# Hybrid encoder layer on eight cores: the pooling map folded into w_out, and a new order of work around feed-forward groups 1, 4 and 5

## The chip, the cores and the metric

The kernel runs on the 8 cores of one Trainium2 chip, one program on every core, with no traffic between cores. Each core has a matrix engine (TensorE, PE in the rows; PEld is its weight load), a vector engine (VectorE, DVE), an activation engine (ScalarE, ACT), GpSimd (POOL) and SyncE (SP), which only issues transfers. The metric is the device time of the slowest core in microseconds; less is better.

## The reference

One layer of an encoder, for one prompt of 2048 rows and 64 sample rows per core, model width 1024:

```python
z = rmsnorm(x) @ w_in                    # q (512) | k (128) | v (128) | u (512)
a = window attention(q, k, v)            # 64-row chunks, 192 keys, sinks, relative bias
for g, w in enumerate((2, 4, 8, 16)):    # pooling, 128 channels per group
    diff = (trailing_sum_w(u_g) / count - u_g)
    m_g = (diff @ w_pool[g]) * scale_g
x = x + rmsnorm(concat(a, m) @ w_out)
x = x + rmsnorm(swiglu(rmsnorm(x)))      # w_gate, w_up: 1024 x 2816, w_down: 2816 x 1024
x = x + sigmoid(x @ w_ple_gate) * (p @ w_ple)
```

The outputs are x, the last keys and values, and the last 15 rows of u.

## The kernel before

Rows are handled in 17 tiles: 0 to 15 of 128 prompt rows, 16 of the 64 sample rows. Each engine has its own program, written out by hand in one order; engines meet at semaphores, and an instruction that waits holds up everything behind it on its engine.

**Attention phase.** A loop over 41 steps n. Attention item a (64 queries) has its scores made in step n = a, its exponents (`exps`) on ScalarE in the same step, its probabilities transposed (`p_transposes`) in step a + 2 and multiplied by V (`p_times_v`) in step a + 3, whose result `o_copy` brings to aT. A slot is 256 rows, two tiles, four steps. In each slot the input projections (`proj`) of the next slot are made; GpSimd forms the window sums and VectorE writes the differences to dT (`window_diff`). `pool_map(s)` multiplies dT by the four 128x128 blocks of w_pool (already scaled, in wpl), and `pool_copy(s)` brings the products to plT. `w_out_rows(t)` multiplies aT and plT of a tile by w_out (tile wo, eight blocks of 128 rows: four for attention, four for pooling) in steps 6, 8, 10 and so on. Results are in the eight PSUM banks; `ring` hands out banks 3 to 7, after 25 uses 3 to 5 alone, and `rows_ring` banks 6 and 7.

**Feed-forward.** The tiles go in six groups, (0,1,2), (3,4,5), (6,7,8), (9,10,11), (12,13), (14,15,16); their widths are 384, 384, 384, 384, 256 and 320 columns. For each of 22 chunks c, `gate_up(g, c)` makes a gate and an up product of 8 matmuls each in two banks, (0,1) for even c and (2,3) for odd c; `silu` on ScalarE reads the gate into sg, `times_up` on VectorE multiplies by the up product into actT. Then `down` runs per tile. Chunks 0 to 15 of group 0 are made inside the last attention steps (times `GU_AT`). While group g runs, the last stage of group g - 1 (`ple_rows`, `ple_tanh`, `ple_add`) is done between its chunks.

The norm of a tile ahead of the feed-forward: load of x from memory into xn[0] (`x1_load`, on SyncE for tiles 4 and 5, on GpSimd for the others), `row_squares` on ScalarE, `norm_rows` on GpSimd into hb, then a transposing transfer issued by SyncE into hT2 (tiles 3 to 15; it waits for the last up product of the group before) or transposes on TensorE (tiles 0 to 2 and 16), then `norm_cols` on VectorE, which scales it in hT2. xn[0] is one buffer: the load of tile t waits for `norm_rows` of the tile before. The chunks after which `row_squares` stands are `next_at`: 17 in group 0, 15 and 18 in the others, the third tile after the last chunk.

The parts of SyncE's order that the text speaks of, between the attention phase and group 1:

```python
sp.wait_ge(d_pn, 34)
sp.dma_start(out=gb[:], ...g_ffn_post...).then_inc(ld_gb[1], 16)   # 512 KB
sp.wait_ge(st_kv, 16 * 9)
x1_load(4)
xs_load(0); xs_load(1)                                             # 512 KB each
norm_transposes(3)
x1_load(5)
norm_transposes(4); norm_transposes(5)
```

Of the kernel before, what the change touches and what calls it, by code (L numbers as in the profile page):

```python
# [93 lines left out]
def build_program():  # L94
# [59 lines left out]
    dT = sb("dT", [128, 4, 320], BF16)  # L154
# [21 lines left out]
    plT = [sb("plT0", [128, 4, 256], BF16), sb("plT1", [128, 4, 320], BF16)]  # L176
# [131 lines left out]
    def down_order(g):  # L308

        tiles, after = GROUPS[g], list(GROUPS[g + 1] if g < 5 else ())  # L310
# [15 lines left out]

    def stat(kind, n):
# [11 lines left out]
    ring = itertools.chain((3, 4, 5, 6, 7) * 5, itertools.cycle((3, 4, 5)))  # L339
# [4 lines left out]
    PL = [((0, 1), (2, 3)) if s < 7 else ((0,), (1,), (2,), (3,)) for s in range(8)]  # L344
    N_pl = numbered((s, gs) for s in range(8) for gs in PL[s])
# [9 lines left out]
    with contextlib.ExitStack() as stack:  # L355
# [9 lines left out]
        ld_wpl = sem("ld_wpl"); ld_wo = sem("ld_wo"); ld_wpg = sem("ld_wpg"); ld_wpe = sem("ld_wpe")  # L365
# [25 lines left out]
        g_step = sem("g_step"); d_fix = sem("d_fix"); d_dm = sem("d_dm"); d_dt = sem("d_dt"); d_uc = sem("d_uc"); a_pl = sem("a_pl")  # L391
# [26 lines left out]
        def hb_read(n):  # L418

            if n - 17 in N2_DMA:  # L420
                return hT_landed(n - 17)
            key = ("n1", n) if n < 17 else ("n2", n - 17)
            return full[P.bank(key)], P.filled(key)
# [4 lines left out]
        def tensor(pe):  # L428
            def norm_transposes(kind, t, bank):
                n = t if kind == "n1" else 17 + t  # L430
                rows = rows_of(t)
                for s, v in P.take((kind, t), bank, (d_hT[kind], t + 1)):
                    pe.wait_ge(s, v)
# [70 lines left out]
            def pool_map(s):  # L504
                n = slot_len(s)
                pe.wait_ge(d_dt, N_dt[WINDOWS[s][-1], 3])
                if s == 0:
                    pe.wait_ge(d_wpl, 1)
                for gs in PL[s]:
                    bank = next(ring)  # L510
                    for sm, v in P.take(("pl", s, gs), bank, (a_pl, N_pl[s, gs])):
                        pe.wait_ge(sm, v)
                    for j, gi in enumerate(gs):
                        m = pe.matmul(PF[bank][:, j * n:(j + 1) * n], wpl[:, gi, :], dT[:, gi, 0:n], start=True, stop=True)
                    m.then_inc(full[bank], 1)
# [83 lines left out]
            def w_out_rows(t):  # L599
# [4 lines left out]
                pe.wait_ge(a_pl, N_pl[s, PL[s][-1]])  # L604
                pe.wait_ge(a_o, 2 * t + 2 if t < 16 else NITEM)
                for hf in range(2):
# [3 lines left out]
                    for j in range(8):  # L610
                        src = aT[s % 2] if j < 4 else plT[s % 2]
# [3 lines left out]
            def gate_up(g, c):  # L615
                n = GN[g]
                if g == 0 and c < EARLY:
# [147 lines left out]
            for n in range(STEPS):  # L765
# [9 lines left out]
                if 0 <= n - LAG - 1 < NITEM:  # L775
                    p_times_v(n - LAG - 1)
                if i < 7:
# [7 lines left out]
                if rows_first:  # L785
                    w_out_rows(WO_AT[n])
                if 0 <= n - LAG < NITEM:
                    p_transposes(n - LAG)
                if 1 <= i < 9 and cc == 0:
                    pool_map(i - 1)  # L790
# [8 lines left out]
                if i < 7:  # L799
                    for z in z_of(i + 1, *((), (1, 2), (), (7, 8))[cc]):  # L800
                        proj(i + 1, z)
                    if cc in (1, 3):
                        v_rows(2 * i + 2 + cc // 2)
                for c in GU_AT.get(n, ((), ()))[1]:
# [7 lines left out]
            for g in range(6):  # L812
                for c in range(EARLY if g == 0 else 0, NFC):
                    gate_up(g, c)
                    if c in PT_AT[g] and PT_AT[g][c] >= DMA_T:
# [33 lines left out]
        def scalar(act):  # L849
# [3 lines left out]
            def row_squares(kind, t):  # L853
                rows = rows_of(t)
                n = t if kind == "n1" else 17 + t
                c = stat(kind, t)
# [6 lines left out]
                else:  # L863
                    src = xn[0]
                    act.wait_ge(*((ld_x1, 16 * (X1_SP.index(t) + 1)) if t in X1_SP else (ld_x1g, 16 * (t - 3 - len([u for u in X1_SP if u < t]) + 1))))
# [62 lines left out]
            def pool_copy(s):  # L928
                n = slot_len(s)
                for gs in PL[s]:  # L930
                    key = ("pl", s, gs)
                    full_of(key)
                    act.activation(out=plT[s % 2][:, gs[0]:gs[-1] + 1, 0:n], in_=PF[P.bank(key)][:, 0:len(gs) * n].rearrange("p (g t) -> p g t", t=n),
                                   func=AF.Copy).then_inc(a_pl, 1)
# [87 lines left out]
            def ple_tanh(t):  # L1022
                rows = rows_of(t)
                full_of(("pg", t, 0)); full_of(("pg", t, 1))
                if t == 14:
                    full_of(("n2", 16))
                if t > 14:
# [25 lines left out]
            for n in range(STEPS):  # L1053
                i, cc = n // 4, n % 4
                if 0 <= n - LAG - 1 < NITEM:
                    o_copy(n - LAG - 1)
                if i < 7:
# [9 lines left out]
                if 1 <= i < 9 and cc == 0:  # L1067
                    pool_copy(i - 1)
# [12 lines left out]
                if i < 7 and cc in (1, 3):  # L1081
                    v_copy(2 * i + 2 + cc // 2)
                if n == 27:
# [49 lines left out]
        def vector(dve):  # L1133
# [3 lines left out]
            def norm_cols(kind, t):  # L1137
                rows = rows_of(t)
                key = (kind, t)
                if kind == "n2" and t in N2_DMA:  # L1140
                    a = 128 * GROUPS[[g for g in range(6) if t in GROUPS[g]][0]].index(t)
                    dve.wait_ge(*hT_landed(t))
                    dve.tensor_tensor(out=hT2[:, :, a:a + 128], in0=hT2[:, :, a:a + 128],
# [64 lines left out]
            def window_diff(w, gi):  # L1208
                s, p = w
                win = ((winA, winB) if p == 0 else winS)[gi % 2]  # L1210
                dve.wait_ge(g_step, N_step[w, gi])
                if p == 1:
# [594 lines left out]
```

## Time and profile before

| | us |
|---|---|
| median of 3 runs | 810.45 (809.85 to 811.3) |
| profiled execution, own time | 814.87 |
| its span on the slowest core (core 3) | 813.1 |
| spans of the eight cores | 802.9 to 813.1 |
| TensorE busy | 771.6 (95%) |
| VectorE, ScalarE, GpSimd busy | 341.8, 288.0, 212.5 |

The span runs from the first to the last instruction of a core; the own time has 1.8 us more around it. Busy times of TensorE overlap at their ends, since matmuls are pipelined, so the distance between two starts tells what a group of matmuls costs when they run back to back. Idle time in square brackets stands ahead of the instruction that ended it, with what released it.

### The profile page before, as it was taken

The numbers are of one execution on the slowest core, as the hardware profiler recorded it, in microseconds if no ns is written. First come the engines' busy times: TensorE is split into PE (matmuls) and PEld (weight loads), VectorE is DVE, ScalarE is ACT, GpSimd is POOL, SyncE is SP. The second block draws the span as 40 slices with busy tenths as digits, with TensorE's granted clock in tenths as the row PEclk, the third lists the DMA queues.
The fourth block names the chain that finished last, engine by engine and source line by source line (L and its number), as shares of the span: only waits on it lengthen the run. The fifth ranks groups of instructions, "written<-read, shape, count | busy, mean of one in ns | idle before, by whom it ended". The sixth has DMA issues, their size and how long they took to land.

```text
span 813.1 us, 12960 instructions; the slowest of 8 cores (802.9 to 813.1 us)
## 1 busy us (share of the span) xinstructions
PE 771.6 (95%) x5020; PEld 462.8 (57%) x5020; DVE 341.8 (42%) x751; ACT 288.0 (35%) x736; POOL 212.5 (26%) x280
## 2 busy tenths in 40 slices
PE   4879999999999999999999999999999999899997
PEld 3657667666555554555545555455555775466643
DVE  3474788677764421522332331333213332332125
ACT  2275778777542231222212222122221231122133
POOL 2274676665721124100320013000111003200010
PEclk9888999999999999999999999999999999999999
DMA  9895539329799997924520234103330245122001
GB/s 194 199 172 110 134 103 196 112 78 177 133 208 193 177 179 138 181 49 105 131 53 17 71 98 104 43 17 98 97 83 1 43 106 127 16 62 55 1 2 64
DMA packets 68221, 83.86 MB, mean 103 GB/s; under 512 B 36344, under 2 KB 50042, under 8 KB 68161
## 3 DMA queue, kind: packets, MB, share of 16 engines
q0 software_dynamic: 21808, 32.02, 25.2%
q1 hardware_dynamic: 45729, 50.28, 21.8%
q10 hardware_dynamic: 624, 0.75, 0.4%
q8 instruction: 40, 0.66, 0.3%
q14 instruction: 20, 0.16, 0.1%
HBM read 83.34 MB, written 17.66 MB: 124 GB/s over the span
## 4 chain that ended last, share of the span: by engine, by line
PE 63%; DMA 5%; DVE 2%; POOL 2%; issue 1%; ACT 1%; SPq 0%; ACTq 0%; POOLq 0%; DVEq 0%
PE PS L630 17%; PE PS L637 17%; PE PS L653 17%; PE PS L728 6%; DMA xn<-sc_x 3%; PE PS L612 3%; PE PS L718 2%; POOL hb L1534 1%; DMA hT<-hb 1%; DMA y_p<-xn 1%; DMA pT<-pbf 0%; DVE PS L1345 0%; ACT hb L868 0%; POOL stats L1481 0%; DMA x2T<-x2b 0%
## 5 line engine op out<-in xcount | busy, mean ns | idle before, releaser
L630 PE MATMUL PS<-hT,wg 128*128 128x384 bf16 (+2 forms) x1056 | 179.3, 313 | 4.0 <-ACT sg L963 2.0
L637 PE MATMUL PS<-hT,wu 128*128 128x384 bf16 (+2 forms) x1056 | 179.2, 313 | 0.8 <-DVE actT L1299 0.8
L630 PEld LDWEIGHTS PS<-hT,wg 128*128 128x128 bf16 x1056 | 102.3, 98 | 61.5 <-issue 2.9
L637 PEld LDWEIGHTS PS<-hT,wu 128*128 128x128 bf16 x1056 | 103.2, 98 | 55.2 <-DVE actT L1299 1.0
L1299 DVE TENSOR_TENSOR actT<-PS,sg 128x384 bf16<-128x384 f32 (+2 forms) x116 | 60.2, 519 | 153.5 <-PE PS L637 142.8
L963 ACT ACTIVATE sg<-PS 128x384 f32<-128x384 f32 (+2 forms) x116 | 53.0, 457 | 149.5 <-PE PS L630 119.0
L1478 POOL TENSOR_SCALAR stats<-stats 128x1 f32<-128x1 f32 (+1 forms) x50 | 12.8, 256 | 239.0 <-ACT hb L868 101.8
L1522 POOL TENSOR_TENSOR Pn<-Sb,stats 128x768 bf16<-128x768 f32 (+3 forms) x36 | 47.3, 1315 | 75.3 <-DVE stats L1258 65.9
L451 PE MATMUL PS<-hT,wA 128*128 128x256 bf16 (+1 forms) x504 | 66.7, 288 | 0.0
L653 PE MATMUL PS<-wd_b,actT 128*128 128x512 bf16 (+1 forms) x272 | 64.6, 381 | 0.0
L653 PE MATMUL PS<-wd_c,actT 128*128 128x512 bf16 (+1 forms) x272 | 63.4, 379 | 0.0
L941 ACT ACTIVATE Sb<-Sb,stats 128x193 f32<-128x193 f32 (+3 forms) x132 | 57.7, 444 | 14.6 <-DVE stats L1244 11.5
L1549 POOL DMA_DIRECT2D pbf<-p_p x16 | 9.0, 565 | 203.9 <-DMA pT<-pbf 203.9
L1308 DVE SCALAR_TENSOR_TENSOR PS<-PS,stats,gb 128x1024 f32<-128x1024 f32 x16 | 20.7, 1291 | 92.8 <-POOL stats L1481 92.8
L728 PE MATMUL PS<-wpg,x2T 128*128 128x512 bf16 x256 | 57.9, 379 | 0.3 <-DMA x2T<-x2b 0.3
L451 PEld LDWEIGHTS PS<-hT,wA 128*128 128x128 bf16 x504 | 50.8, 102 | 9.2 <-issue 0.2
L653 PE MATMUL PS<-wd_a,actT 128*128 128x512 bf16 (+1 forms) x204 | 50.9, 387 | 0.0
L973 ACT ACTIVATE x2b<-PS 128x1024 bf16<-128x1024 f32 x14 | 14.3, 1023 | 94.0 <-PE PS L653 83.3
L1345 DVE SCALAR_TENSOR_TENSOR PS<-sig_x,PS 128x1024 f32<-128x1024 f32 x14 | 17.2, 1230 | 69.1 <-ACT sig_x L1029 69.1
L653 PEld LDWEIGHTS PS<-wd_b,actT 128*128 128x128 bf16 (+1 forms) x272 | 27.0, 99 | 32.4 <-issue 1.1
L653 PEld LDWEIGHTS PS<-wd_c,actT 128*128 128x128 bf16 (+1 forms) x272 | 26.8, 99 | 31.9
L728 PEld LDWEIGHTS PS<-wpg,x2T 128*128 128x128 bf16 x256 | 24.9, 98 | 30.9 <-DMA x2T<-x2b 1.2
(179 smaller groups left out, 983.4 us busy)
## 6 DMA issues: line engine op xcount, KB each, us to landing
xn<-sc_x SPq DMA_DIRECT2D x13, 512.0 KB, 3.7
xn<-sc_x POOLq DMA_DIRECT2D x11, 512.0 KB, 4.5
y_p<-xn SPq DMA_DIRECT2D x11, 512.0 KB, 2.6
xe<-x_p SPq DMA_DIRECT2D x8, 512.0 KB, 6.3
xn<-x_p SPq DMA_DIRECT2D x8, 512.0 KB, 7.4
wg<-w_gate POOLq DMA_DIRECT2D x4, 1024.0 KB, 13.1
wu<-w_up POOLq DMA_DIRECT2D x4, 1024.0 KB, 19.0
sc_x<-xe SPq DMA_DIRECT2D x8, 512.0 KB, 5.7
```

Source lines behind the costliest of these rows:

```text
L451: m = pe.matmul(PF[bank][:, j * n:(j + 1) * n], wA[:, k, wc:wc + 128], hT[s % 2][:, k, 0:n], start=(k == 0), stop=(k == 7))
L612: m = pe.matmul(PF[bank][0:b_ - a, :], src[:, j % 4, a:b_], wo[:, j, hf * 512:(hf + 1) * 512], start=(j == 0), stop=(j == 7))
L630: m = pe.matmul(PF[gbank][:, 0:n], wg[blk][:, k, cc:cc + 128], hT2[:, k, 0:n], start=(k == 0), stop=(k == 7))
L637: m = pe.matmul(PF[ubank][:, 0:n], wu[blk][:, k, cc:cc + 128], hT2[:, k, 0:n], start=(k == 0), stop=(k == 7))
L653: m = pe.matmul(PF[bank + hf][0:rows, :], actT[:, c, j * 128:j * 128 + rows], wd(c)[:, hf * 512:(hf + 1) * 512], start=(c == 0), stop=(c = ...
L728: m = pe.matmul(PF[4 + hf][0:rows, :], x2T[:, k, 0:rows], wpg[:, k, hf * 512:(hf + 1) * 512], start=(k == 0), stop=(k == 7))
L941: act.activation(out=Sb[a % 2][:, pi, 0:1 + nk], in_=Sb[a % 2][:, pi, 0:1 + nk], func=AF.Exp, bias=stats[:, c0 + pi:c0 + pi + 1], scale=1. ...
L963: act.activation(out=sg[:, 0:GN[g]], in_=PF[b][:, 0:GN[g]], func=AF.Silu).then_inc(a_sg, 1)
L1299: dve.tensor_tensor(out=actT[:, c, 0:n], in0=PF[P.bank(uk)][:, 0:n], in1=sg[:, 0:n], op=ALU.mult).then_inc(d_act, 1)
L1308: dve.scalar_tensor_tensor(out=pq[0:rows, :], in0=pq[0:rows, :], scalar=stats[0:rows, c + 4:c + 5], in1=gb[0:rows, :], op0=ALU.mult, op1=A ...
L1345: dve.scalar_tensor_tensor(out=PQ[3][0:rows, :], in0=sig(t)[0:rows, :], scalar=1.0, in1=PQ[3][0:rows, :], op0=ALU.add, op1=ALU.mult).then_ ...
L1522: pool.tensor_tensor(out=Pn[a % 2][:, 0:np_, k0:k0 + nk], in0=Sb[a % 2][:, 0:np_, 1:1 + nk], in1=stats[:, c0 + 8:c0 + 8 + np_].unsqueeze(2 ...
```

## The change

There are three parts.

**Folding.** `pool_map`, `pool_copy` and plT go. Instead, in step 4 TensorE transposes the four blocks of w_pool and ScalarE copies them to wplT; in steps 5 and 6 four `fold` products (two matmuls of 512 columns each) multiply each pooling block of w_out by w_pool, and `fold_copy` writes the result over that block of wo. From then on w_out_rows reads dT itself, which gets two buffers in the place of plT. The load of wo is split in two, the pooling rows first. When `w_out_rows` stands first in a step, `p_transposes` moves in front of its last four matmuls. `ring` drops banks 6 and 7 after 20 uses.

**Step 5.** `exps(5)` comes ahead of the copy of the cache keys (ck) on ScalarE.

**Groups.** The norm of tile 3 moves into steps 37 and 38; its transposing transfer goes to x2T right after the attention phase, and `norm_cols` scales it from there to hT2 after the last up product of group 0. In group 0, `row_squares` after chunk 17 is now that of tile 4. In group 4, gate and up share one bank, c % 4. Tile 16 is normed ahead of 14 and 15, in group 4 itself: squares of 16, 14, 15 after chunks 4, 10 and 16, TensorE's transposes of tile 16 after chunk 10, and the loads of p placed between the norms.

```diff
-    plT = [sb("plT0", [128, 4, 256], BF16), sb("plT1", [128, 4, 320], BF16)]
+    dT = [sb("dT0", [128, 4, 256], BF16), sb("dT1", [128, 4, 320], BF16)]
...
+    N2_ORDER = tuple(range(14)) + (16, 14, 15)
...
-    ring = itertools.chain((3, 4, 5, 6, 7) * 5, itertools.cycle((3, 4, 5)))
+    ring = itertools.chain((3, 4, 5, 6, 7) * 4, itertools.cycle((3, 4, 5)))
...
+            def fold(gi):
+                if gi == 0:
+                    pe.wait_ge(a_wplT, 1)
+                    pe.wait_ge(ld_wop, 16)
+                for hf in range(2):
+                    bank = next(rows_ring)
+                    for sm, v in P.take(("fold", gi, hf), bank, (a_fold, gi + 1)):
                         pe.wait_ge(sm, v)
+                    pe.matmul(PF[bank], wplT[:, gi, :], wo[:, 4 + gi, hf * 512:(hf + 1) * 512], start=True, stop=True).then_inc(full[bank], 1)
...
                     for j in range(8):
-                        src = aT[s % 2] if j < 4 else plT[s % 2]
+                        if item is not None and (hf, j) == (1, 4):
+                            p_transposes(item)
+                        if (t, hf, j) == (0, 0, 4):
+                            pe.wait_ge(a_fold, 4)
+                        src = aT[s % 2] if j < 4 else dT[s % 2]
...
             def gate_up(g, c):
                 n = GN[g]
+                if g == 4:
+                    bank = c % 4
+                    for s, v in P.take(("g", g, c), bank, (d_act, act_done(g, c))):
+                        pe.wait_ge(s, v)
+                    P.place["u", g, c] = P.place["g", g, c]
+                    for w, c0 in ((wg, 0), (wu, 256)):
+                        ...
+                    m.then_inc(full[bank], 1)
+                    return
...
+            def fold_copy(gi):
+                full_of(("fold", gi, 0)); full_of(("fold", gi, 1))
+                act.activation(out=wo[:, 4 + gi, :], in_=PQ[3], func=AF.Copy).then_inc(a_fold, 1)
...
# ScalarE, attention steps
                 if 0 <= n - LAG - 1 < NITEM:
                     o_copy(n - LAG - 1)
+                if n == 6:
+                    fold_copy(2)
...
+                if n < NITEM:
+                    exps(n)
                 if n == 5:
                     full_of(("ck",))
...
-                if n < NITEM:
-                    exps(n)
-                if 1 <= i < 9 and cc == 0:
-                    pool_copy(i - 1)
+                if n == 4:
+                    wplT_copy()
+                if n in (5, 6):
+                    fold_copy(3 * n - 15)
...
+                if n == 5:
+                    fold_copy(1)
...
+                if n == 37:
+                    row_squares("n2", 3)
             for g in range(6):
-                after = GROUPS[g + 1] if g < 5 else ()
-                next_at = (17,) if g == 0 else (15, 18)
+                after = ((4, 5), GROUPS[2], GROUPS[3], GROUPS[4], (16, 14, 15), ())[g]
+                next_at = (17,) if g == 0 else (4, 10, 16) if g == 4 else (15, 18)
...
# GpSimd
-                    pool.dma_start(out=wo[:], in_=w_out.rearrange("(k p) c -> p k c", p=128)).then_inc(ld_wo, 16)
+                    pool.dma_start(out=wo[:, 4:8, :], in_=wov[:, 4:8, :]).then_inc(ld_wop, 16)
+                    pool.dma_start(out=wo[:, 0:4, :], in_=wov[:, 0:4, :]).then_inc(ld_wo, 16)
...
                 if n == 36 + LAG:
+                    norm_rows("n2", 3)
                     full_of(("O", 35))
                     load_down(1)
...
# SyncE
+                if t == 3:
+                    sp.wait_ge(d_x1, 34)
+                else:
+                    last = ("u", g - 1, NFC - 1)
+                    sp.wait_ge(full[P.bank(last)], P.filled(last))
+                sp.dma_start(out=x2T[:] if t == 3 else hT2[:, :, a:a + 128], in_=hb[n % 2][:], transpose=True).then_inc(ld_hT[t % 2], 16)
```

## Rows read from the trace of the kernel before

**Rows 1.** Windows: stretch, its length, busy us of PE, PEld, DVE, ACT, POOL, clock

```profile
80.00:100.00 20.00, 19.77 (x179) 13.63 (x178) 16.19 (x49) 15.51 (x52) 13.07 (x13) 1.00 0.69 146
```

**Rows 2.** Timeline of TensorE in group 4: start, us, instructions, idle before

```profile
632.20 1.05 PE L637 MATMUL PS<-hT,wu 128*128 128x256 bf16 x8 [0.76 <-DVE actT L1299]
...
648.49 1.05 PE L630 MATMUL PS<-hT,wg 128*128 128x256 bf16 x8 [0.44 <-ACT sg L963]
...
671.37 1.02 PE L718 MATMUL PS<-wpe,pT 128*128 128x512 bf16 x4 [0.31 <-DMA pT<-pbf]
...
680.53 1.05 PE L630 MATMUL PS<-hT,wg 128*128 128x256 bf16 x8 [1.13 <-ACT sg L963]
...
694.58 0.42 PE L436 MATMUL PS<-ident,hb 64*128 64x64 bf16 x8 [2.63 <-POOL hb L1534]
```

**Rows 3.** Chain that ended last, in group 4: start, us, instructions

```profile
682.45 9.06 PE PS L653 x42
...
695.00 11.21 PE PS L653 x44
```

**Rows 4.** Windows: the stretch after the transposes of tile 16

```profile
696.00:698.00 2.00, 2.00 (x6) 0.71 (x5) 1.97 (x3) 0.00 (x0) 0.00 (x0) 0.50 0.01 4
```

**Rows 5.** Timeline of ScalarE in group 4: squares of tiles 15 and 16

```profile
679.05 1.06 ACT L868 ACTIVATE hb<-xn 128x1024 bf16<-128x1024 f32 x1 [2.03 <-DMA xn<-sc_x]
...
690.35 1.06 ACT L868 ACTIVATE hb<-xn 64x1024 bf16<-64x1024 f32 x1 [8.01 <-DMA xn<-sc_x]
```

**Rows 6.** Timeline between group 0 and group 1

```profile
327.15 1.24 DVE L1143 TENSOR_TENSOR hT<-hT,gcol 128x1024 bf16<-128x1024 bf16 x1 [8.76 <-DMA hT<-hb]
...
331.00 1.46 PE L630 MATMUL PS<-hT,wg 128*128 128x384 bf16 x8 [2.01 <-DVE xn L1312]
```

**Rows 7.** Timeline in chunks 17 to 20 of group 0

```profile
287.33 0.57 SPq L1725 DMA_DIRECT2D gb<-g_ffn_post  x1
...
289.22 1.05 ACT L868 ACTIVATE hb<-xn 128x1024 bf16<-128x1024 f32 x1
...
295.14 1.46 PE L630 MATMUL PS<-hT,wg 128*128 128x384 bf16 x8
```

**Rows 8.** DMA issues in the same stretch: KB each, us to landing

```profile
gb<-g_ffn_post SPq DMA_DIRECT2D x1, 512.0 KB, 7.5
```

**Rows 9.** Chain in the same stretch: the load of tile 4

```profile
293.39 8.99 DMA xn<-sc_x
```

**Rows 10.** Timeline of TensorE in step 28: a pooling map and what follows

```profile
207.24 0.60 PE L514 MATMUL PS<-dT,wpl 128*128 128x256 bf16 x4
207.68 0.61 PE L436 MATMUL PS<-ident,hb 128*128 128x128 bf16 x8
```

**Rows 11.** Timeline of step 6: TensorE, then ScalarE

```profile
70.61 0.34 PE L530 MATMUL PS<-kT,qT 64*128 64x192 bf16 x4
...
71.33 1.04 PE L451 MATMUL PS<-hT,wA 128*128 128x256 bf16 x8
...
73.24 1.03 PE L612 MATMUL PS<-wo,aT 128*128 128x512 bf16 x4
...
71.90 0.38 ACT L947 ACTIVATE aT<-PS 128x256 bf16<-128x256 f32 x1
...
72.68 0.45 ACT L941 ACTIVATE Sb<-Sb,stats 128x193 f32<-128x193 f32 x1
```

**Rows 12.** Timeline of step 21: TensorE behind ScalarE

```profile
159.67 0.40 PE L548 MATMUL PS<-ident,Pn 128*128 128x128 bf16 x4 [1.72 <-ACT aT L947]
...
155.03 1.08 ACT L933 ACTIVATE plT<-PS 128x512 bf16<-128x512 f32 x2 [1.32 <-PE PS L514]
```

**Rows 13.** Timeline of steps 1 and 5: GpSimd, then TensorE

```profile
41.56 0.99 POOL L1573 DMA_DIRECT2D wo<-w_out  x1
...
61.16 5.06 PE L589 MATMUL PS<-identf,spx 15*128 15x15 f32 x32
```

**Rows 14.** DMA issues in steps 0 to 6: KB each, us to landing

```profile
wo<-w_out POOLq DMA_DIRECT2D x1, 2048.0 KB, 21.8
```

More of the change, by code:

```diff
@@ L308, in down_order @@
     def down_order(g):
-        tiles, after = GROUPS[g], list(GROUPS[g + 1] if g < 5 else ())
+        tiles, after = GROUPS[g], [t for t in (GROUPS[g + 1] if g < 5 else ()) if t != 16]
         out = []
@@ L429, in norm_transposes @@
             def norm_transposes(kind, t, bank):
-                n = t if kind == "n1" else 17 + t
+                n = place_of(kind, t)
                 rows = rows_of(t)
-                for s, v in P.take((kind, t), bank, (d_hT[kind], t + 1)):
+                for s, v in P.take((kind, t), bank, (d_hT[kind], turn(kind, t) + 1)):
                     pe.wait_ge(s, v)
@@ L502, in last_u_rows, with wpl_transposes @@
                 m.then_inc(full[bank], 1)
[L504 to L511, printed above, removed]
+            def wpl_transposes():
+                bank = next(ring)
+                for sm, v in P.take(("wplT",), bank, (a_wplT, 1)):
+                    pe.wait_ge(sm, v)
+                pe.wait_ge(d_wpl, 1)
+                for gi in range(4):
+                    m = pe.transpose(PSB[bank][:, gi * 128:(gi + 1) * 128], wpl[:, gi, :], ident[:])
+                m.then_inc(full[bank], 1)
[6 more added lines that the diff above has]
+                    for sm, v in P.take(("fold", gi, hf), bank, (a_fold, gi + 1)):
                         pe.wait_ge(sm, v)
-                    for j, gi in enumerate(gs):
-                        m = pe.matmul(PF[bank][:, j * n:(j + 1) * n], wpl[:, gi, :], dT[:, gi, 0:n], start=True, stop=True)
-                    m.then_inc(full[bank], 1)
+                    pe.matmul(PF[bank], wplT[:, gi, :], wo[:, 4 + gi, hf * 512:(hf + 1) * 512], start=True, stop=True).then_inc(full[bank], 1)
             def scores(a):
@@ L616, in gate_up @@
                 n = GN[g]
+                if g == 4:
[3 more added lines that the diff above has]
+                    P.place["u", g, c] = P.place["g", g, c]
+                    if c == 0:
+                        pe.wait_ge(d_hT["n2"], GROUPS[g][-1] + 1)
+                    for w, c0 in ((wg, 0), (wu, 256)):
+                        blk = min(c // 4, 4)
+                        cc = (c - 4 * blk) * 128
+                        for k in range(8):
+                            m = pe.matmul(PF[bank][:, c0:c0 + 256], w[blk][:, k, cc:cc + 128], hT2[:, k, 0:256], start=(k == 0), stop=(k == 7))
+                    m.then_inc(full[bank], 1)
+                    return
                 if g == 0 and c < EARLY:
@@ L1441, in vector @@
                     times_up(g, c)
+                    if g == 4 and c == 10:
+                        norm_cols("n2", 16)
                     if c in PT_AT[g] and PT_AT[g][c] >= DMA_T:
@@ L1609, in gpsimd @@
                 before = GROUPS[g - 1] if g > 0 else ()
-                after = GROUPS[g + 1] if g < 5 else ()
-                for t in before:
-                    p_load(t + 2)
-                for t in after:
+                after = ((4, 5), GROUPS[2], GROUPS[3], GROUPS[4], (16, 14, 15), ())[g]
+                if g != 4:
+                    for t in before:
+                        p_load(t + 2)
+                for j, t in enumerate(after):
+                    if g == 4:
+                        p_load(before[j] + 2)
                     norm_rows("n2", t)
-                    if t < 16 and t + 1 not in X1_SP:
-                        x1_load(t + 1)
+                    if t != 15:
+                        u = N2_ORDER[N2_ORDER.index(t) + 1]
+                        if u not in X1_SP:
+                            x1_load(u)
                     if t == 5:
```

99 lines of the change are left out of this document (56 added, 43 removed).

## The prediction

> **What bounds the kernel now.** I read the cores first; the slowest, core 3, is the one profiled. Then the windows: from step 7 on TensorE is busy for 19.77 of 20 us at full clock, with ScalarE and VectorE at 15 to 16 [rows 1]. The kernel is a TensorE program with a few holes. A product that goes away saves its time on TensorE, a hole that closes saves its length, and work moved to another engine counts only where TensorE then waits for it. So I went through TensorE's timeline for holes that the change touches and asked at each new wait who is late.
>
> In group 4 the reader sees four kinds of holes [rows 2]: 0.76 us for VectorE at the start, 0.44 twice (after chunks 8 and 14; one is shown) and 1.13 at chunk 21 for ScalarE, 0.31 for a transfer, and 2.63 for the norm of tile 16 between the two `down` tiles. Between groups 0 and 1 there is one of 2.01 [rows 6]. In step 21 there is one of 1.72 [rows 12].
>
> **Group 4.** With gate and up in one bank and four banks in turn, a chunk may be four chunks late before TensorE waits, instead of two. A chunk costs 1.75 us here (eight matmuls of 256 columns start 0.87 apart from the next eight, twice the 0.44 that four take [rows 10]), so the slack is 7 us. What holds up ScalarE and VectorE is `ple_tanh` with the cast behind it, 3 to 4 us, and the squares of tile 15 waiting 2.03 us for their load [rows 5]; this is inside the slack. Removed: 0.76 + 0.44 + 0.44 + 1.13 = 2.8 us. The norm of tile 16 comes some 30 us earlier, ahead of the tiles whose loads of p wait for transposes, so the 2.63 go; its eight transposes (0.42) only move. They use bank 6 between `ple_rows` 9 and 10, and their scaling must be done when `ple_rows(10)` wants the bank, two chunks later: 3.9 us for some 2 us of work.
>
> That hole also cost clock. Behind it the granted clock is 0.50, the lower of the two levels, 1.2 GHz [rows 4], and the chain has 44 matmuls in 11.21 us where 42 took 9.06 just before [rows 3]; 44 would take 9.49, so 1.7 us are lost and come back. One hole grows: the transfer for `ple_rows(11)` hangs on the end of `ple_rows(10)`, not on the chunks, so when the 0.44 between them goes, its 0.31 grows to about 0.9. Group 4 together: 2.8 + 2.6 + 1.7 - 0.6 = **6.5 us saved**; bounds 5 and 7.1.
>
> **Between groups 0 and 1.** TensorE waits for `ffn_norm(0)`, which frees bank 0. VectorE could not do it earlier, as `norm_cols(5)` stands ahead and waited 8.76 us for the transposed tile 5 [rows 6]. With tile 3 normed in steps 37 and 38, tiles 4 and 5 follow earlier and that transfer is done before TensorE leaves `down`. **2.0 us saved**, bound 0 if tile 5 is still late.
>
> **The new wait in group 0.** This is the step that speaks against the change. `row_squares` after chunk 17 was that of tile 3, whose load had long landed; now it is that of tile 4. Its load is issued by SyncE, and it stands behind the last store of the attention phase and behind gb, issued at 287.33 [rows 7]. So it cannot be issued before about 287.9, whatever GpSimd has done by then. ScalarE comes to these squares at 289.22 [rows 7], and behind them in its order are silu(18) to silu(21). TensorE has two chunks in hand: it wants bank 0 back from silu(18) at 295.14 [rows 7]. For no wait the load must land by 293.4, within 5.5 us. The nearest rows, under the same weight loads: gb took 7.5 us from its issue [rows 8], and the load of tile 4, issued when gb was nearly through, took 8.99 [rows 9]. Lower bound of landing: 287.9 + 9.0 = 296.9. Upper bound: gb first, to 294.8, and then what the load of tile 4 took from there before, to 302.4. I take 300, near the middle. Then squares 1.15, silu 0.5 and 0.1 between them: bank 0 is free at 301.8, **6.7 us late** (3.6 to 9.1). A hole of this size is longer than the 2.63 that brought the clock down, so I add the same 1.7: **8.4 us lost**, bounds 3.6 and 10.8. Behind this TensorE `down` starts later, so nothing else in this stretch is late: wd_b and wd_c have slack, and tile 5 lands during `down`.
>
> The Trainium skill (DMA: Bandwidth & Descriptors, Queues, rings and completion order) says that each of the 16 engines goes round between the queues and takes the descriptors of one ring in order. By it the load queues behind gb and the landing is at the upper end, 302.4, which would make the whole change 2.4 us worse than my sum.
>
> **Folding, what goes.** Four products of 256 columns take 0.44 us of TensorE [rows 10]. Slot 0 has its map in step 4, where TensorE waits for VectorE anyway: nothing. Slots 1 to 6: 6 x 0.44 = 2.6; slot 7 with 320 columns 0.55. Sum 3.2 us. ScalarE loses two copies per slot, 1.08 us with 1.32 of waiting ahead in step 20 [rows 12]. Behind them are the squares and the `o_copy` for which TensorE waits 1.72 in step 21; I take 1.5 of it as saved (0 to 1.7). **4.7 us saved**, bounds 3.2 and 5.4.
>
> **Folding, what comes.** The transposes of w_pool take the map's place in step 4, in its hole. The eight fold products of 512 columns cost 9.06 / 42 = 0.216 each [rows 3], 1.7 us. The load of w_out is issued at 41.56, and all of it took 21.8 us [rows 13, 14]; its pooling half now comes first, by my estimate at 52.5, and fold(0) at 61.16, where the first products of `sample_caches` started [rows 13], so I count no wait. All folds share banks 6 and 7, so each waits for the ScalarE copy of the one before. A copy is 1024 wide; two copies of 512 took 1.08 [rows 12], I take 1.05.
>
> fold(1) stands behind v_rows(4); its copy comes after the V copy, which ended when `o_copy(3)` started at 71.90 [rows 11]; fold(0) has moved this by 0.4 to 72.3, so copy(1) ends at 73.4. TensorE is ready for fold(2) at 71.33 [rows 11] + 0.86 for two folds = 72.2: wait 1.3. Then `w_out_rows(0)` needs bank 6 from copy(3). ScalarE's order from fold(2) on, at 73.5: the two products 0.43, copy(2) 1.05, the query copy 0.3, exps(6), four of 0.45 [rows 11], and copy(3) 1.05: 78.1. TensorE needs 0.86 for two folds and the 1.91 between 71.33 and 73.24 [rows 11] and is there at 76.2: wait 1.9. From here TensorE is the bound [rows 1], so this isn't caught up: 1.7 + 1.3 + 1.9 = **4.9 us lost**; bounds 1.7 if the copies are never late, 6.6 if the clock falls once more. `exps(5)` ahead of the key copy makes the exponents earlier, but TensorE is busy throughout: 0. The transposes moved into `w_out_rows` and the ring of three banks: 0, each bank's last reader is long done.
>
> **Sum.** Own time 814.87 - 6.5 - 2.0 + 8.4 - 4.7 + 4.9 = 815.0. The profiled execution is 4.4 us above the median; the difference of +0.1 goes on the median: 810.45 + 0.1 = **810.5 us**. The change neither gains nor loses: two holes close and two open.
>
> **The rivals.** (a) The load of tile 4 lands in time. It needs 5.5 us or less; in its favour is only that gb and it would be alone on SyncE's queue, against it the 7.5 and 8.99. Then 8.4 less: 802.1. Chance 0.15. (b) The fold copies are not late: ScalarE gets ahead since exps(5) no longer waits behind the keys. Then 3.2 less: 807.3. For it speaks that ScalarE sat idle before the key copy; against it that copy(1) is tied to V rows which TensorE makes just then. 0.15. (c) The other side: SyncE's ring is served strictly in order, landing at 302.4. This costs 2.4 more, 812.9; with the clock falling behind the two waits of step 6 too, 1.7 more, 814.6. It is slower from a landing at 301.5 on. 0.25. (d) The pooling part gives only its products, since the hole of step 21 has another cause as well, and tile 5 is still late: 1.5 + 2.0 more, 814.0. 0.05. The forecast, no such step off by more than 2 us in sum: 0.40, its own range 808.3 to 812.7.
>
> **How the numbers follow.** 0.2% is 1.6 us, about what a measurement of this kernel can tell from no change. Faster: (a), (b) and a seventh of the forecast's case, 0.36; slower: (c), (d) and a tenth of it, 0.34; same: the rest, 0.30. The range leaves out half of (a) and the far end of (c): 803.5 to 814.5.
>
> **What would show it.** Group 0: `row_squares` in chunk 17 waits for DMA xn, and one L630 has an idle of some 6 us ahead, released by ScalarE; lower clock behind. Between groups 0 and 1: no hole. Group 4: no hole above 1 us, `down` of both tiles back to back in 19 us. Step 6: idle of 1.3 before fold(2) and 1.9 before the first w_out product, both released by the copy into wo. L514 is gone, and the step from 155 to 160 has no 1.7. The prediction is wrong if the load of tile 4 lands within 5.5 us of its issue, or if ScalarE's holes in steps 5 and 6 swallow the copies.

## The result and the profile after

The changed kernel takes 817.07 us (median of 4 executions) beside 810.66 for the kernel before on the same chip; the ratio is 1.0065, with a 95% interval of 1.0045 to 1.0085. It is slower by 0.45 to 0.85%, outside my 803.5 to 814.5. I had said 810.5, no change. (One of the four executions, at 896 us, was disturbed on one half of the chip; such executions are left out of every ratio and of every mean over the cores.)

Before predicting I had looked at the spans of the eight cores, but had read the holes on the slowest alone. So I start with all eight. Their spans, after and then before:

```profile
core 2: 813.7 us, clock 0.982
core 3: 807.4 us, clock 0.992
...
core 6: 814.6 us, clock 0.981
core 7: 815.4 us, clock 0.983
```

```profile
core 0: 802.9 us, clock 0.995
core 1: 806.4 us, clock 0.993
...
core 3: 813.1 us, clock 0.984
```

The profiled core is 7 after and was 3 before, and cores of one program differ by 8 to 10 us. So the stages are compared below as means over the eight cores. The columns are the kernels before and after and two of the experiments, one with the folding alone and one with the group changes alone, one profiled execution of each; in us:

| stretch | before | after | fold alone | groups alone |
|---|---|---|---|---|
| step 3 to step 7 | 30.0 | 34.9 | 34.9 | 30.5 |
| step 7 to chunk 16 of group 0 | 208.3 | 202.0 | 202.2 | 208.6 |
| chunk 16 to the first `down` | 15.65 | 24.5 | 15.65 | 24.7 |
| `down` of group 0 to group 1 | 29.3 | 28.4 | 29.6 | 28.4 |
| groups 1 to 3 | 295.9 | 295.9 | 296.1 | 295.9 |
| group 4 | 76.6 | 74.3 | 79.3 | 71.4 |
| group 5 to the end | 106.9 | 106.4 | 107.1 | 106.8 |

Four of the experiments below have the group 4 of the changed kernel untouched, and it takes 74.7 to 75.1 in them where it is 74.3 here, so a difference below 1 us in that row says little.

Now the rows that answer to those of before. Group 0, core 7 after, first the timeline of SyncE and ScalarE, then that of TensorE, then the clock (columns as in [rows 1]):

```profile
287.40 0.57 SPq L1796 DMA_DIRECT2D gb<-g_ffn_post  x1
288.08 0.81 SPq L1719 DMA_DIRECT2D xn<-sc_x  x1
...
300.92 1.06 ACT L910 ACTIVATE hb<-xn 128x1024 bf16<-128x1024 f32 x1 [11.53 <-DMA xn<-sc_x]
...
302.50 2.74 PE L664 MATMUL PS<-hT,wg 128*128 128x384 bf16 x8 [7.14 <-ACT sg L1005]
...
302.00:304.00 2.00, 1.50 (x5) 0.74 (x6) 0.90 (x2) 0.94 (x3) 1.67 (x3) 0.50 1.03 173
```

The load is issued right behind gb, lands at about 300.9, and TensorE stands for 7.14 us (4.5 to 7.5 on the eight cores, 6.4 on their mean); behind it the clock is at 0.50. In [rows 7] the squares there had no wait. The boundary to group 1 has no hole any more, where [rows 6] had 2.01.

Step 6 of core 7, TensorE and ScalarE, and the clock behind it (columns as in [rows 1]):

```profile
72.82 0.61 PE L530 MATMUL PS<-wo,wplT 128*128 128x512 bf16 x2 [0.41 <-ACT wo L976]
...
77.62 1.38 PE L631 MATMUL PS<-wo,aT 128*128 128x512 bf16 x4 [1.97 <-DVE dT L1273]
78.79 1.91 PE L631 MATMUL PS<-wo,dT 128*128 128x512 bf16 x4
...
76.47 1.01 ACT L976 ACTIVATE wo<-PS 128x1024 bf16<-128x1024 f32 x1
...
78.00:80.00 2.00, 2.00 (x6) 0.70 (x5) 0.00 (x0) 0.00 (x0) 1.22 (x1) 0.54 1.16 154
```

The 1.97 is put down to VectorE's dT, but TensorE starts when the copy that began at 76.47 ends: that copy frees bank 6. The same four products took 1.03 in [rows 11]; here 1.38 and 1.91, as the clock has fallen to 0.54. The 0.41 ahead of fold(2) is not typical: on five cores it is 1.11, as on core 0:

```profile
69.75 0.60 PE L530 MATMUL PS<-wo,wplT 128*128 128x512 bf16 x2 [1.11 <-ACT wo L976]
```

In step 21 the 1.72 of [rows 12] is 0.42:

```profile
161.99 0.40 PE L563 MATMUL PS<-ident,Pn 128*128 128x128 bf16 x4 [0.42 <-ACT aT L989]
```

Group 4 on TensorE, its only holes, and behind them the chain through both `down` tiles:

```profile
663.21 1.02 PE L752 MATMUL PS<-wpe,pT 128*128 128x512 bf16 x4 [1.34 <-DMA pT<-pbf]
...
680.18 1.02 PE L752 MATMUL PS<-wpe,pT 128*128 128x512 bf16 x4 [1.82 <-DMA pT<-pbf]
```

```profile
690.14 17.91 PE PS L687 x83
```

All of [rows 2] has gone and the products of `down` run 0.216 apart (17.91 / 83), as 9.06 / 42 in [rows 3]. But two holes are new. SyncE shows why: the transpose of p stands behind the load of xn, and that waits until the store of y has landed.

```profile
654.62 0.34 SPq L1755 DMA_DIRECT2D y_p<-xn  x1
659.04 0.33 SPq L1727 DMA_DIRECT2D xn<-sc_x  x1
659.46 1.15 SPq L1746 DMA_TRANSPOSE pT<-pbf  x1
```

### The profile page after: what moved, and what is told of

Read it like the earlier page. It is cut to its first block, busy times and chain, and to the rows that moved or that the text cites. A ratio compares the mean times of both kernels' runs of the same rounds, so it can differ in the third digit from the quotient of the medians.

```text
span 815.4 us, 12887 instructions; the slowest of 8 cores (807.4 to 815.4 us)
## 1 busy us (share of the span) xinstructions
PE 769.5 (94%) x5000; PEld 460.3 (56%) x5000; DVE 343.9 (42%) x751; ACT 284.6 (35%) x723; POOL 212.0 (26%) x281
## 4 chain that ended last, share of the span: by engine, by line
PE 76%; DMA 4%; POOL 3%; ACT 3%; issue 2%; DVE 2%; SPq 0%; POOLq 0%; ACTq 0%; DVEq 0%
PE PS L687 20%; PE PS L664 17%; PE PS L671 16%; PE PS L762 7%; PE PS L631 6%; PE PS L458 3%; PE PS L648 2%; PE PS L752 2%; DMA xn<-sc_x 2%; DMA y_p<-xn 1%; POOL Pn L1581 1%; PE PS L588 1%; ACT Sb L983 1%; PE PS L563 1%; POOL stats L1540 0%
## 5 line engine op out<-in xcount | busy, mean ns | idle before, releaser
L664 PE MATMUL PS<-hT,wg 128*128 128x384 bf16 (+1 forms) x880 | 157.6, 322 | 7.1 <-ACT sg L1005 7.1
L671 PE MATMUL PS<-hT,wu 128*128 128x384 bf16 (+1 forms) x880 | 157.2, 322 | 0.0
L664 PEld LDWEIGHTS PS<-hT,wg 128*128 128x128 bf16 x880 | 85.7, 98 | 61.6 <-ACT sg L1005 7.5
L671 PEld LDWEIGHTS PS<-hT,wu 128*128 128x128 bf16 x880 | 86.5, 98 | 53.0 <-issue 1.2
L1299 DVE CUSTOM_DVE_ANT_0 Sb<-PS,bias 128x193 f32<-128x193 f32 x120 | 35.3, 349 | 17.0 <-PE PS L545 17.0
```

Source lines behind the costliest of these rows:

```text
L664: m = pe.matmul(PF[gbank][:, 0:n], wg[blk][:, k, cc:cc + 128], hT2[:, k, 0:n], start=(k == 0), stop=(k == 7))
L671: m = pe.matmul(PF[ubank][:, 0:n], wu[blk][:, k, cc:cc + 128], hT2[:, k, 0:n], start=(k == 0), stop=(k == 7))
L1299: dve.tensor_tensor_reduce(out=sb_[:, pi, 0:1 + nk], in0=src, in1=add, scale=-1.0, scalar=3.0e38, op0=ALU.add, op1=ALU.min, accum_out=stat ...
```

## The experiments

Twelve kernels. Their times stand beside the kernel before, timed on the same chip in the same hour (811.7 to 812.7). The mean over cores is 806.4 to 806.6 before, 811.3 after the change.

**The changed kernel taken apart.** First the folding with the new order of step 5 (`gate_up`, the order of tiles and their squares as before).

> The kernel before with the folding and the step 5 order alone, the feed-forward groups as before. From the stages of the two profiles, mean over the eight cores: steps 3 to 7 4.9 us longer (in the slowest cores 6.1, since three of eight cores ran both the step 5 stretch in 16.4 us and the first w_out rows in 5.2), then 6.4 us shorter up to w_out of tile 16, nothing after that. Theory (the parts of the change do not act on each other): mean of the cores 1.5 us shorter than before, slowest core level with before, 810 to 812. Rival (the new holes ahead of the last-stage products in group 4 come from the fold, which moves the instruction fetches of TensorE against the stores): group 4 is longer than before here too, by up to 3 us, 813 to 814.

813.7 us, ratio 1.0021 (1.0003 to 1.0039); mean of the cores 808.0, 1.4 longer than before. The forecast for the first two stretches held, and yet it is slower: group 4, whose code is the same, takes 79.3 instead of 76.6. The rival was right that the fold acts on group 4, though not at the place that it named. On all eight cores the hole ahead of tile 16 is now 2.5 to 2.8, where before it was 0 to 1.8 and 2.63 on the profiled core alone; the clock falls behind it. Core 0 of this kernel:

```profile
693.19 0.41 PE L435 MATMUL PS<-ident,hb 64*128 64x64 bf16 x8 [2.77 <-POOL hb L1558]
```

The load of x for tile 16 lands 6.8 to 7.0 us after its issue there, where it was 4.3 to 6.0 before (6.9 on core 3). A fetch of instructions begins 1.0 to 1.4 us behind this issue on every core, and before it began 0.8 to 1.5 us ahead of it. This fits what is shown further down for the stores, but no run isolates it, and core 3 of before had the late load without it. The group changes alone:

> The kernel before with the changes to the feed-forward groups alone, no folding. From the stages of the profiles so far, mean over the cores: the hole in chunks 17 to 20 of group 0 with the clock behind it +8.9, the boundary to group 1 -0.9, step 41 and before 0. Group 4: the changed kernel had 74.3 us there, with 3.0 of it in holes where an instruction fetch falls into a store; the kernel before 76.6. Theory (fetches decide): without the fold the fetches of group 4 lie elsewhere, as TensorE has other instructions ahead, and the store of tile 9 is undisturbed again if they lie at 19 us from the group's start as before the change: group 4 is 71 to 74. Sum +2.4 to +5.4 over the kernel before, 813 to 816. Rival (the group change alone makes the holes ahead of the last-stage products): 74.3 in group 4 as with the fold, 817.

815.2 us, 1.0044 (1.0024 to 1.0065); mean 809.8, 3.3 longer. Group 4 takes 71.4, 5.2 less than before and 2.9 less than with the fold. The theory held: the forecast was 71 to 74, with the fetches at 19 us from the group's start, and they begin at 18.3 to 18.6. 1.4 and 3.3 make 4.7 of the 4.9 that both cost together.

**Group 0: where is the 8.9 from?**

```diff
-                next_at = (17,) if g == 0 else (4, 10, 16) ...
+                next_at = () if g == 0 else (4, 10, 16) ...
```

> The changed kernel with one edit: in group 0 the squares of tile 4 stand after chunk 21, not after chunk 17. Theory (the hole of 7.1 us in chunks 17 to 20 and the lower clock behind it come from these squares alone): the stretch from chunk 16 of group 0 to the first down product, 8.9 us longer after the change on the mean of the cores, goes back by 8.9. But the squares then come some 2 us later than the 300.9 of the changed kernel, and tile 5, whose load hangs on them, is scaled at about 329 while the first post norm of group 0 could be done at 325: a hole of about 3 ahead of group 1. Net 5 to 6 us faster than the changed kernel, 811 to 812. Rival (the squares' wait is not what holds TensorE; the weights or the store of the last attention rows are): the hole stays, 817.

811.15 us, 0.9985 (0.9966 to 1.0004). The stretch is 15.6 to 15.8 on every core again, as before the change: all 8.9 come from these squares. Ahead of group 1 a hole of 1.3 to 2.2 is back on four of the eight cores; the boundary takes 1.0 longer on the mean, less than I had expected.

```diff
+            x1_load(4)
             sp.wait_ge(d_pn, 34)
             sp.dma_start(out=gb[:], ...)
             sp.wait_ge(st_kv, 16 * 9)
-            x1_load(4)
```

> The changed kernel with one edit: on SyncE the load of tile 4 is issued just ahead of gb instead of behind it. Theory (the load lands 10 to 13 us after its issue because 512 KB of gb lie ahead of it on the same queue): alone it takes the 7.5 us that gb took as the first, and is issued 0.7 earlier; it lands at about 295 on the clock of the changed kernel's profile, the hole is 1 to 2 us instead of 7.1, and the clock does not fall. 6 to 7 us faster than the changed kernel, about 810.5. Rival (the weight loads on the other queue make it late, whatever its place): it lands 9 to 10 us after issue, the hole is 3 to 4, 813 to 814.

812.5 us, 1.0016 (0.9988 to 1.0043). The stretch is 17.8 on the mean, 6.7 less than in the changed kernel. The squares begin 7.6 us after the load is issued (mean; 5.1 to 12.1), where behind gb it was 12.1 (10.2 to 13.2). So gb ahead of the load costs it some 4.5 us; the rest, and its spread, is there without gb, while 2 MB of w_down are on the way, issued at the same time. Four cores have no hole there, the worst one has 5.8, and the slowest core decides: the mean fell by 5.8 us, the time by 0.5%.

**Steps 5 and 6: the copies of the fold.** Spread out, two of them between the products of the sample caches:

```diff
+                        fold(b // 2 + 1)      # after b = 1 and b = 3 of sample_caches
...
+                    for gi in (0, 1, 2):      # ScalarE, behind exps(5)
+                        fold_copy(gi)
```

> The changed kernel with the eight fold products spread: fold(0) ahead of the sample caches, fold(1) and fold(2) between their products, fold(3) at the end of step 5; the copies 0 to 2 stand on ScalarE right after the exponents of step 5, where it was idle for 3.7 us, copy 3 after the V copy. Theory (4.5 us of the stretch from step 4 to step 7 are 1.7 of products and the rest waits for the copies and the clock behind them): the waits of 0.4 and 2.0 in step 6 go and the clock stays up, the stretch is 1.5 us longer than before the change instead of 4.5, and the kernel 3 us faster, 814. Rival (the folds delay the sample caches and the query copies behind them): the same 4.5 appear later in steps 6 and 7, 817.

816.7 us, 1.0046 (1.0028 to 1.0063), ahead of the changed kernel by no more than the two intervals allow. The waits of step 6 are gone and the first w_out rows take 3.55 on every core, but steps 3 to 7 take 34.8 instead of 34.9: step 5 has become 4.1 longer. Its windows on core 6 (columns as in [rows 1]):

```profile
60.00:62.00 2.00, 1.90 (x17) 1.80 (x16) 0.31 (x1) 2.00 (x9) 1.44 (x2) 1.00 0.89 307
62.00:64.00 2.00, 1.47 (x5) 0.64 (x5) 0.00 (x0) 0.81 (x2) 0.00 (x0) 0.56 0.09 35
64.00:66.00 2.00, 2.00 (x11) 2.00 (x10) 0.00 (x0) 0.69 (x1) 0.00 (x0) 0.50 0.00 0
...
70.00:72.00 2.00, 2.00 (x12) 1.50 (x11) 0.00 (x0) 0.07 (x1) 1.65 (x2) 0.50 0.03 1
```

The clock is at its lower level, 0.50, for some 10 us from the products of the sample caches on, which have 15 columns each. Folds put there run at 1.2 GHz: a pair takes 1.04 instead of 0.60. The rival, the same time elsewhere, was right, by another way than it said. The Trainium skill (Perfetto Trace Analysis, Matmul Optimizations) says that the matrix engine's power follows its utilization, so that matmuls should run back to back in batches. Batches alone did not keep the clock up here: in the rows at 0.50 TensorE is busy for 2.00 of 2.00 us. Next, one copy moved:

```diff
+                if n == 6:
+                    fold_copy(3)
                 if n < NITEM:
                     exps(n)
...
-                if n in (5, 6):
-                    fold_copy(3 * n - 15)
+                if n == 5:
+                    fold_copy(0)
```

> The changed kernel with one edit: on ScalarE the last fold copy stands ahead of the exponents of step 6 instead of behind them. Theory (the hole ahead of the first w_out product, 2.0 us on the profiled core, is the time of those four exponents, and the clock falls behind it where the sample caches have already run at the lower one): the hole is about 0.7, the first w_out rows take 3.55 us on every core and not 5.2 on three of them; the stretch from step 6 to 7 is 1.3 to 3 us shorter, mean 1.9, the slowest core 3 us faster, 814. Rival (the exponents are then late for the products of step 8): the same time comes back in steps 7 and 8, 817.

815.8 us, 1.0045 (1.0022 to 1.0068). The hole ahead of w_out is 0.82 on the profiled core, the first rows take 3.55 on all cores, and nothing comes back in steps 7 and 8. Step 6 is 1.9 shorter as expected; steps 3 to 7 together gain 1.2, as step 5 had more cores at the long time. The mechanism held; the gain of 0.2% lies inside the intervals.

**Group 4: the two new holes.** First the transpose of p alone ahead of the load that waits (in SyncE's loop, for tiles 10 and 11):

> The changed kernel with one edit: for tiles 10 and 11 SyncE issues the transpose of p ahead of the load of x for tile t + 2, which waits until the store of y has landed. Theory (the new holes of 1.1 and 1.9 us ahead of the last-stage products of tiles 10 and 11 come from this wait, since the store takes 3.7 to 4.6 us where it took 2.7 to 3.3): both holes close, group 4 is 3 us shorter than in the changed kernel, the kernel 3 us faster, 814. Rival (the transposes wait for the load of p, or for the end of the products two tiles before): the holes stay, 817.

820.3 us, 1.0092 (1.0068 to 1.0116), and a miss. The holes of this kernel are one group of products further on:

```profile
666.87 3.63 PE L762 MATMUL PS<-wpg,x2T 128*128 128x512 bf16 x16 [1.63 <-DMA x2T<-x2b]
...
684.38 5.31 PE L762 MATMUL PS<-wpg,x2T 128*128 128x512 bf16 x16 [2.55 <-DMA x2T<-x2b]
```

I had moved one of two transfers past the wait and left the other behind it. On the mean of the cores the holes are 1.9 and 2.3, where they were 1.1 and 1.9, and group 4 takes 76.9; why they became longer, and not only moved, no run shows. Both moved:

```diff
-                    if t < DMA_T:
+                    if t < DMA_T and t not in (10, 11):
                         ple_transposes(t)
...
+                    if t in (9, 10):
+                        ple_transposes(t + 1)
                     xs_load(t + 3)
```

> The changed kernel with one edit: for tiles 10 and 11 SyncE issues both transposes, that of p and that of x, ahead of the load which waits for the store of y. Moving that of p alone moved the hole to the products of x (1.6 and 2.6 us there, for 1.3 and 1.8 before). Theory: with both ahead of the wait, x being cast at the time when the store is issued, neither product waits; the two holes close, group 4 is 3 us shorter, and the kernel 3 us faster, 814. Rival (a transposing transfer issued while the store is in flight is itself late): a hole of 1 us or more stays at each, no faster than 816.

812.9 us, 1.0017 (0.9998 to 1.0035). Group 4 takes 70.81 on each of the eight cores, 3.5 less than in the changed kernel. The store itself is no faster, 5.0 us in its window; nothing hangs on it now. But why does it land late? The same window, around the store of tile 9, in the changed kernel and then in the kernel before (core 7 of each):

```profile
q8 instruction: 1, 0.02, 1.1%
issues: line engine op xcount, KB each, median us to landing
y_p<-xn SPq DMA_DIRECT2D x1, 512.0 KB, 4.4
```

```profile
q1 hardware_dynamic: 218, 0.83, 45.0%
issues: line engine op xcount, KB each, median us to landing
y_p<-xn SPq DMA_DIRECT2D x1, 512.0 KB, 2.6
```

A packet of instructions (queue q8), 16 KB on one DMA engine, goes through just then. To see whether it is the cause, the next kernel moves the fetches and nothing else:

```diff
+                    if g in (2, 3):
+                        pe.wait_ge(a_fold, 4)    # satisfied since step 6
                     gate_up(g, c)
```

> The changed kernel with 44 more waits on TensorE's program that are long satisfied, one ahead of each chunk of groups 2 and 3; no data and no order changes. Theory (the store of y for tiles 9 and 10 lands 1 to 2 us later than before the change because a fetch of TensorE's instructions, 16 KB for 256 instructions on one of the 16 DMA engines, now falls into it): 44 instructions earlier in the program move every fetch behind them about 2.5 to 3 us earlier, at or ahead of the store's issue; the store of tile 9 lands in 2.7 again, the first hole of 1.1 us closes and the second one changes. 1 to 2 us faster, 815 to 816. Rival (the store is late for another reason, as the load of p or the weights): holes and landings as in the changed kernel, 817.

814.1 us, 1.0017 (1.0003 to 1.0030); mean 808.9 for 811.3. The store's window has no instruction packet any more; the first hole is gone on every core, and of the second one 0.3 to 0.9 is left on four:

```profile
q1 hardware_dynamic: 216, 0.82, 52.6%
issues: line engine op xcount, KB each, median us to landing
y_p<-xn SPq DMA_DIRECT2D x1, 512.0 KB, 2.6
```

For five kernels, over all eight cores, in us from the start of group 4 (the holes are those ahead of the last-stage products of tiles 10 and 11, means):

| kernel | stores of tiles 9, 10 issued | fetches begin | holes |
|---|---|---|---|
| before | 21.3, 36.7 | 19.4 to 20.0, 39.4 to 39.6 | 0, 0.5 |
| after | 20.4, 36.5 to 37.4 | 20.9 to 21.8, 37.5 to 38.3 | 1.1, 1.9 |
| after, 44 waits more | 20.4, 35.6 to 36.0 | 18.6 to 19.2, 34.6 to 35.7 | 0, 0.3 |
| groups alone | 20.4, 35.6 to 35.9 | 18.3 to 18.6, 34.3 to 35.9 | 0, 0.3 |
| before, 44 waits more | 21.3, 36.7 to 36.9 | 15.7 to 16.3, 33.3 to 34.2 | 0, 0 |

Only in the changed kernel does a fetch begin within 1.5 us behind both stores, on every core. With the 44 waits group 4 takes 71.5, and groups 1 to 3, where the waits stand, 295.9 as before; from group 5 to the end it is 107.3 for 106.4, which no run explains. Moving the fetch gives 2.8 us in group 4 and taking the dependence away 3.5: the holes were this collision, made into holes by SyncE's order. The same shift in the kernel before:

> The kernel before with 44 long satisfied waits on TensorE, one ahead of each chunk of groups 2 and 3, and nothing else. Theory (the place of the instruction fetches alone moves the time of group 4): the fetches of group 4, at 19.4 and 39.4 us from its start, come some 3 us earlier, at 16.7 and 36.5, and the second then meets the store of tile 10, issued at 36.7: its landing goes from 3 to over 4 us, the hole ahead of the last-stage products of tile 10's successor from 0.3 to 1.5 to 2, and group 4 is 1 to 1.5 us longer. Rival (fetches don't matter): group 4 as before, 76.6 on the mean of the cores.

810.5 us, 0.9992 (0.9981 to 1.0003). The sign of my forecast was wrong: the fetches moved by 3.5 to 6 us, not by 3 (last row of the table), and cleared the second store too. Both stores land in 2.6 to 2.8, the hole ahead of `ple_rows(11)` closes, and group 4 takes 75.5 for 76.6. Of the 1.1, 0.5 are this hole; the rest is hardly more than profiles of one group 4 differ by, and the interval of the whole kernel includes no change. That the place of the fetches alone closes a hole was right.

**A better version.** The four edits together (the load ahead of gb, squares of tile 4 after chunk 20, the last copy first, both transposes first):

> The changed kernel with four edits together: the load of tile 4 ahead of gb, its squares after chunk 20, the last fold copy ahead of the exponents of step 6, and both transposes of tiles 10 and 11 ahead of the load that waits for a store. By the single runs: the load and the squares give 8.9 back and leave no hole ahead of group 1, the copy 1.2, the transposes 3.5: 13.6 less than the changed kernel on the mean of the cores, 797.5 against 811.3, and 803 to 805 for the slowest, 0.9% below the kernel before. Rival (a part of the gains only moves, as tile 5 or a clock that falls elsewhere): 807 or more.

802.9 us, 0.9892 (0.9871 to 0.9913): 1.1% faster than the kernel before. The mean of the cores is 798.4. Ahead of group 1 a hole of 1.0 to 2.5 is left on five cores, since tile 5 follows tile 4. Without the folding:

> The same kernel without the folding: the groups alone, with the load of tile 4 ahead of gb, its squares after chunk 20, and the transposes first. Theory (the fold costs 3.7 us in steps 3 to 7 with the last copy first and gives 6.4 up to w_out of tile 16): 2.7 us slower than with the fold on the mean of the cores; the slowest core 1 to 3 us slower, 805 to 807. Rival (the fold's gain is eaten in the slowest core by the step 5 stretch, 16.4 us where it was 13.9 to 15.4): equal to it or faster.

807.1 us, 0.9946 (0.9927 to 0.9965), mean 801.2. The fold is worth 2.8 us here on the mean of the cores, as the stages said; the medians, which go by the slowest core, differ by 4.2.

## Why the prediction was wrong

By its own terms, against the means over the cores:

| step | predicted | measured |
|---|---|---|
| group 4 | -6.5 | -2.3 |
| between groups 0 and 1 | -2.0 | -0.9 |
| new wait in group 0 | +8.4 | +8.9 |
| folding, what goes | -4.7 | -6.4 |
| folding, what comes | +4.9 | +4.9 |
| group 5 to the end | 0 | -0.4 |
| sum | +0.1 | +3.8 |

The measured terms add to 3.8, and the means of the two profiled executions differ by 3.6; over all executions it is 4.9, since the profiled one of before was 0.9 above its average. The medians differ by 6.4, and the ratio's interval is 3.6 to 6.9 us.

- **Group 4 is the step that failed.** "Group 4 together: 6.5 us saved, bounds 5 and 7.1": it saved 2.3. What the term describes did happen: the small holes and that of tile 16 closed on all cores, and the groups alone save 5.2, inside the bounds. The other 2.9 went into two holes which the groups without the fold hardly have (0.6 at most). What the sum lacked is a term for the fold in group 4, which I put at nothing without a reason: the fold adds 2.7 to the old group 4 (79.3 for 76.6) and 2.9 to the new one (74.3 for 71.4). It changed how many instructions TensorE has ahead of group 4, and so where the fetches fall, against stores on which SyncE's order hangs. For the 2.9 the shifted fetches show this; for the 2.7 it is argued.
- **The other part is the core that I read.** The 2.63 ahead of tile 16 with its 1.7 of clock, and the 2.01 ahead of group 1, are the largest of eight cores. The others had 0 to 1.8 (mean of all 1.2) and 0 to 1.4 (mean of all 0.8); only core 3 lost clock behind tile 16. Its group 4 took 79.1 where the mean is 76.6. This more than covers the 1.3 between the 6.5 and the 5.2 of the groups alone, and the smaller hole is the 1.1 missing between groups 0 and 1. I saw that this execution was 4.4 us above the median, and still took its holes at full size. The slowest core of one execution is the one whose holes happened to be long, so savings read off it are too large, while the new waits come on every core.
- **The new wait in group 0** was right: 7.14 on the profiled core and 6.4 on the mean against 6.7, the load landing at 300.9 against 300, the lower clock behind it. With the 6.4 the clock has 2.5 of the 8.9, where I had 1.7. I had this as the step that speaks against the change, and it does. By the rule of the Trainium skill that I had weighed (DMA: Bandwidth & Descriptors, Queues, rings and completion order) the landing would have been 302.4; the trace lies 1.5 earlier, and the run with the load ahead of gb agrees that a load waits for what is ahead of it in its ring, for 4.5 us of the 12.1.
- **Folding, what comes**: the two waits were right on five cores, 1.11 for 1.3 and 1.96 for 1.9, but these cores lose only 3.3 us against the mean of before, the other three 7.5; that the mean is again 4.9 is partly luck. What I had put only into a bound, the clock, came on three cores: 2, 6 and 7, where step 5 took 16.3 to 16.4 instead of 13 and the first w_out rows 5.23 instead of 3.55. These are the three slowest cores after. Step 5 was uneven before too (10.65 on one core, 13.9 to 15.4 on the others), and its mean is only 0.3 longer; 4.5 of the 4.9 are in step 6. The largest time from step 3 to 7 thus rose from 31.5 to 37.7, by 6.1, where the mean rose by 4.9.
- **Folding, what goes** was undersized by 1.7, and my upper bound of 5.4 was too low (the parts that I named, 3.2 and 1.7, make 4.9). About 0.4 of the 6.4 is chance: two cores of the kernel before took 1.4 and 1.7 longer than the other six. A slot gives 0.44 where I said so, and another 0.17 in the next step in four of the slots; step 21 gave 1.48 for 1.5; step 27 takes 1.0 longer, as TensorE waits 0.93 there for aT from ScalarE. Between step 31 and chunk 12 of group 0 another 1.6 go: 1.2 are the map of slot 7, for which I had 0.55, with the wait for a copy to plT inside it, and 0.5 is a wait for VectorE's transposed probabilities that goes where `p_transposes` stands earlier, which I had put at 0. The fold alone has the same times in these steps; no run takes them apart.

Of the rivals, (c) was on the right side, but only partly for its reason: the clock did fall behind the waits of step 6, on three cores, but it had the landing later and the group 4 term whole.

## What to carry to other kernels

Before a hole is counted as a saving, look for it on every core; one that only the slowest core has may be chance and not structure. Where an engine's queue waits for a store to land ahead of a transfer that the bound engine needs, take the dependence out: here its landing moved by 1 to 2 us with something as remote as the number of instructions that TensorE had been given before. And a load that an in-order engine will wait for goes ahead of the loads that nobody waits for yet.

## What the runs showed of the hardware

- Instruction fetches are transfers like others: 40 of 16 KB in a run of the changed kernel, most of them 0.9 to 1.5 us long, each on one of 16 DMA engines. A 512 KB store that lands in 2.6 us by itself took 3.6 to 4.6 with one beginning within 1.5 us behind its issue, and 44 satisfied waits on TensorE shortened group 4 of the changed kernel by 2.8 us.
- Behind the 15-column products of the sample caches the clock stays at the lower level for a time that differs from core to core. Step 5 takes 12.9 to 13.2 or 16.3 to 16.4 in the changed kernel, and 10.65 to 15.4 in the one before, on cores that run the same program. Windows of cores 0 and 7 of the changed kernel (columns as in [rows 1]):

```profile
66.00:68.00 2.00, 1.95 (x22) 1.36 (x21) 0.07 (x1) 1.76 (x3) 1.85 (x2) 1.00 0.25 61
```

```profile
66.00:68.00 2.00, 2.00 (x13) 1.56 (x13) 1.17 (x4) 1.36 (x2) 0.66 (x1) 0.50 0.00 0
```

The granted clock in the same two microseconds is 1.00 on core 0 and 0.50 on core 7.
